# A staging buffer in two halves, and group-by-group releases with another TensorE order in a state scan

## The edit

The stage buffer of `ssm_input` becomes two halves of four tiles, stored in turn (pieces of 256 bytes in DRAM where they were 512), and a half is freed when its own store has landed. In `ssm_scan` the semaphore `batch_done` is gone: a table `O` is rewritten when the output of its own group, two batches before, is in PSUM. The copy of a group's input weights into `z` moves from VectorE to ScalarE. In TensorE's order the first two `inside` products of a batch stand at its levels 0 and 1 (they stood at levels 5 and 6), and the preparation of the next batch at levels 2 to 6 (it stood at 0 to 4).

```diff
 def ssm_input(...):
-    BLK = 8
+    BLK = 4
...
-        stage = core.sb(ctx, "a_stage", [P, G, BLK * CH])
+        stage = core.sb(ctx, "a_stage", [P, 2, G, BLK * CH])
...
-            pool.sem_inc(stage_free, 1)
+            pool.sem_inc(stage_free, 2)
             for n in range(NT // BLK):
                 later.run(pool, PARTS * n // (NT // BLK), PARTS * (n + 1) // (NT // BLK))
                 pool.wait_ge(blk_ready, BLK * n + BLK)
-                pool.dma_start(u_view[n], stage[:]).then_inc(blk_stored, 16)
-                if n + 1 < NT // BLK:
-                    pool.wait_ge(blk_stored, 16 * n + 16)
+                pool.dma_start(u_view[n ^ 1], stage[:, n % 2, :, :]).then_inc(blk_stored[n % 2], 16)
+                if n >= 1:
+                    pool.wait_ge(blk_stored[(n - 1) % 2], 16 * ((n - 1) // 2) + 16)
                     pool.sem_inc(stage_free, 1)
...
 def ssm_scan(...):
             def table_p(i, s, g):
...
-                dve.tensor_single_scalar(z[g][:, g * LANES:g * LANES + CH], tab.b1[:, gs, :].squeeze(1), 1.0, ALU.mult) \
-                   .then_inc(b_ready, 1)
...
             def table_o(i, s, g):
...
+                dve.wait_ge(y_psum, n + 1)
...
-            def prepare(i, s, wait):
-
+            def prepare(i, s):
                 table_p(i, s, 0)
                 table_p(i, s, 1)
-                if wait is not None:
-                    dve.wait_ge(batch_done, wait)
                 table_o(i, s, 0)
...
         def _(act):
...
                 act.activation(uT[s][g][:], pU[:], ACT.Copy).then_inc(ut_out, 1)
+                act.wait_ge(k_psum, 2 * i + s)
+                act.activation(z[g][:, g * LANES:g * LANES + CH], tab.b1[:, bass.ds(n, 1), :].squeeze(1), ACT.Copy) \
+                   .then_inc(b_ready, 1)
...
-                act.wait_ge(batch_done, b + 1)
...
-                        act.wait_ge(batch_done, 2 * ii + ss)
                     for k in range(LEVELS):
                         copy(i, s, k)
-                        if k < BG and not (last and s == 1):
-                            prepare(ii, ss, k)
+                        if 2 <= k < 2 + BG and not (last and s == 1):
+                            prepare(ii, ss, k - 2)
...
         def _(pe):
-            pe.sem_inc(batch_done, 1)
+            pe.sem_inc(y_psum, 2 * BG)
...
                     for k in range(LEVELS):
-                        if more and k < BG:
-                            turned(ii, ss, k)
-                        if more and 0 < k <= BG:
-                            inner(ii, ss, k - 1)
-                        if k >= LEVELS - 2:
-                            inside(i, s, k - LEVELS + 2)
+                        if k < 2:
+                            inside(i, s, k)
+                        if more and 2 <= k < 2 + BG:
+                            turned(ii, ss, k - 2)
+                        if more and 2 < k <= 2 + BG:
+                            inner(ii, ss, k - 3)
                         scan(i, s, k)
...
-                    b = 2 * i + s
-                    pe.wait_ge(y_psum, BG * b + BG)
-                    pe.sem_inc(batch_done, 1)
```

More of the change, by code:

```diff
@@ L303, in ssm_input @@
     mm, ev = core.sem("a_product", 2), core.sem("a_evacuated", 2)
-    blk_ready, blk_stored = core.sem("a_block_ready"), core.sem("a_block_stored")
+    blk_ready, blk_stored = core.sem("a_block_ready"), core.sem("a_block_stored", 2)
     stage_free = core.sem("a_stage_free")
@@ L325, in ssm_input @@
         pU = [core.ps(ctx, f"a_pU{s}", [P, 2, HALF]) for s in range(2)]
-        stage_v = stage[:].rearrange("p g (t f) -> p g t f", f=CH)
+        stage_v = stage[:].rearrange("p h g (t f) -> p h g t f", f=CH)
         def piece(w, q):
@@ L368, in _ @@
             pool.sem_inc(part_ready, 1)
-            pool.wait_ge(blk_stored, 16 * (NT // BLK))
+            pool.wait_ge(blk_stored[1], 16 * (NT // BLK // 2))
         @block.vector
@@ L474, in evacuate @@
                     act.wait_ge(mm[s], 2 * i + n + 3)
-                    act.activation(stage_v[:, n * 32:n * 32 + 32, bass.ds(BLK - 1 - t % BLK, 1), :].squeeze(2),
+                    act.activation(stage_v[:, bass.ds(t // BLK % 2, 1), n * 32:n * 32 + 32, bass.ds(BLK - 1 - t % BLK, 1), :].squeeze(3).squeeze(1),
                                    pU[s][:, n, :].rearrange("p (g f) -> p g f", f=CH), ACT.Copy) \
@@ L706, in ssm_scan @@
     y_psum, y_out, y_st = core.sem("s_y_in_psum"), core.sem("s_y_out"), core.sem("s_y_stored")
-    batch_done = core.sem("s_batch_done")
     vstep, ostep, tab_o = core.sem("s_dve_step"), core.sem("s_dve_step_o"), core.sem("s_table_o")
@@ L860, in prepare @@
                 out_k(i, s)
-            prepare(0, 0, None)
+            prepare(0, 0)
             def body(i, first, last):
@@ L867, in body @@
                         ii, ss = at(i, s, 1)
-                        prepare(ii, ss, 2 * ii + ss)
+                        prepare(ii, ss)
             pairs(dve, NB // 2, body)
@@ L872, in _ @@
         def _(act):
+            act.wait_ge(zeroed, BG + 2)
             act.sem_inc(ut_out, 1)
@@ L903, in gelu @@
                 for g in range(BG):
-                    act.wait_ge(y_psum, number(i, s, g) + 1)
+                    act.wait_ge(y_psum, number(i, s, g) + 2 * BG + 1)
                     q = (s * BG + g) * CH
```

## The program it belongs to

```python
u = (h @ w_in).astype(f32)
...
def chunk_step(carry, u_blk):
    h_re, h_im = carry
    bu_re = jnp.einsum('btgk,gpk->btgp', u_blk, bb_re)
    bu_im = jnp.einsum('btgk,gpk->btgp', u_blk, bb_im)
    A_re, A_im, S_re, S_im = lax.associative_scan(
        _complex_affine_combine, (a_re, a_im, bu_re, bu_im), axis=1)
    ...
    y = (jnp.einsum('btgp,gkp->btgk', st_re, cr)
         - jnp.einsum('btgp,gkp->btgk', st_im, ci))
...
y = ys.transpose(1, 0, 2, 3, 4).reshape(bsz, seq, SSM_WIDTH) + d_skip.astype(f32) * u
y = jax.nn.gelu(y).astype(h.dtype)
```

## The kernel as it stood

| | us |
|---|---|
| median of three runs | 6899.11 |
| the profiled execution | 6898.08 |
| its span | 6896.5 |
| busy in the span: TensorE | 6242.9 (91%) |
| VectorE | 3347.1 (49%) |
| ScalarE | 2050.2 (30%) |
| GpSimd | 1723.2 (25%) |
| busy of 50 us, 850 to 900 us (scan): TensorE | 41.06 |
| VectorE | 27.65 |
| ScalarE | 20.00 |

### Profiler output for the unedited kernel

One profiled execution on the slowest core, in us unless ns is written; L12 is line 12 of the kernel. 1 busy time (PEld: TensorE's weight loads), 2 busy tenths in 40 slices (PEclk: granted clock), 3 DMA queues, 4 the chain that ended last, 5 costly groups with the idle time before them and its releaser, 6 DMA issues. The chain is left out here.

```text
span 6896.5 us, 88183 instructions
## 1 busy us (share of the span) xinstructions
PE 6242.9 (91%) x29593; PEld 5117.9 (74%) x29594; DVE 3347.1 (49%) x4781; ACT 2050.2 (30%) x3301; POOL 1723.2 (25%) x1493
## 2 busy tenths in 40 slices
PE   5996877999996999999997999998996799999994
PEld 3774555788875888888886888886775688888883
DVE  5446674444336564555544322223445654556554
ACT  1113443222222343444425300001111233444434
POOL 4362221676003222222220000000001222222222
PEclk8998999999998999999998999998998999999997
DMA  4333222543224675676746444343333465677766
GB/s 149 119 108 100 87 85 83 194 148 134 76 76 137 202 219 168 206 215 197 218 118 208 176 175 162 137 146 134 130 131 122 143 186 168 193 222 237 216 201 243
DMA packets 530812, 1098.30 MB, mean 159 GB/s; under 512 B 49150, under 2 KB 127054, under 8 KB 530714
## 3 DMA queue, kind: packets, MB, share of 16 engines
q1 hardware_dynamic: 418816, 806.11, 34.0%
q0 software_dynamic: 77936, 274.13, 15.5%
q10 hardware_dynamic: 33964, 16.83, 0.8%
HBM read 835.18 MB, written 261.78 MB: 159 GB/s over the span
## 5 line engine op out<-in xcount | busy, mean ns | idle before, releaser
L127 PE MATMUL conv_p<-conv_x_lo,conv_w_hi 128*128 128x512 f32 x1536 | 601.3, 391 | 0.0
L128 PE MATMUL conv_p<-conv_x_hi,conv_w_lo 128*128 128x512 f32 x1536 | 598.6, 390 | 0.0
L129 PE MATMUL conv_p<-conv_x_hi,conv_w_hi 128*128 128x512 f32 x1536 | 598.5, 390 | 0.0
L1844 DVE SCALAR_TENSOR_TENSOR m_o<-m_pO,m_weight_of,m_gate 128x512 f32<-128x512 f32 x320 | 237.2, 747 | 723.5 <-PE m_pO L1564 396.1
L1811 DVE TENSOR_TENSOR m_w_lo<-m_w_raw,m_w_hi 128x1024 fp32r<-128x1024 f32 x496 | 577.6, 1214 | 0.0
L1619 ACT ACTIVATE m_xT_hi<-m_pX 128x512 fp32r<-128x512 f32 x320 | 191.6, 599 | 1152.6 <-PE m_pB L129 994.2
L127 PE MATMUL m_pA<-m_w_lo,m_xT_hi 128*128 128x512 f32 x1280 | 517.0, 404 | 5.7 <-DVE m_xT_lo L1822 5.7
L1560 PE MATMUL m_pO<-m_w_lo,m_hT_hi 128*128 128x512 f32 x1280 | 512.8, 401 | 0.5 <-ACT m_hT_hi L1624 0.5
L1607 ACT ACTIVATE m_w_hi<-m_w_raw 128x1024 fp32r<-128x1024 f32 x512 | 505.4, 1053 | 0.0
L129 PE MATMUL m_pA<-m_w_hi,m_xT_hi 128*128 128x512 f32 x1280 | 502.9, 393 | 0.0
L128 PE MATMUL m_pA<-m_w_hi,m_xT_lo 128*128 128x512 f32 x1280 | 499.9, 391 | 0.0
(11 more groups left out here) (388 smaller groups left out, 12684.5 us busy)
## 6 DMA issues: line engine op xcount, KB each, us to landing
m_w_raw<-in_moe_w_dram SPq DMA_DIRECT2D x384, 1024.0 KB, 7.0
conv_x_hi<-hT_hi SPq DMA_DIRECT2D x24, 2048.0 KB, 8.6
conv_x_lo<-hT_lo SPq DMA_DIRECT2D x24, 2048.0 KB, 13.3
glu_ada<-in_ada_w_dram POOLq DMA_DIRECT2D x96, 256.0 KB, 3.2
a_x<-in_x_dram SPq DMA_DIRECT2D x32, 512.0 KB, 3.6
a_ada<-in_ada_w_dram POOLq DMA_DIRECT2D x64, 256.0 KB, 3.1
u<-a_stage POOLq DMA_DIRECT2D x4, 4096.0 KB, 19.3
s_u<-u SPq DMA_DIRECT2D x64, 256.0 KB, 2.7
```

The source lines that it names most:

```text
L127: pe.matmul(out, lh, rl, start=start, stop=False)
L128: pe.matmul(out, ll, rh, start=False, stop=False)
L129: return pe.matmul(out, lh, rh, start=False, stop=stop)
L1844: dve.scalar_tensor_tensor(out=ob[:, n, :], in0=pO[:, n, :], scalar=wslot[:, bass.ds(tile_, 1)], in1=gate2[:, n, :], op0=ALU.mult, op1=ALU ...
```

## Expected

TensorE was taken to bound the input product, and VectorE's then TensorE's stretch in series each scan batch. From 6899 us, 20 and 36 us go: 6843, say 6845 us, 8 in 10 between 6820 and 6874.

## Timing with the edit

New time over old: 1.0074, so slower.

The kernel after takes 6949.92 us (median, 6946.3 to 6954.93), against 6898.7 us before: a ratio of 1.0074, 95% interval 1.0057 to 1.0092. It is slower. The profiled executions have spans of 6947.3 us and 6896.5 us, 50.8 us apart.

What follows compares the result with a forecast made beforehand.

Steps and rivals of the forecast that it cites:

- the input product wins about 20 us: Input product: two half-size buffers cover each store with four tiles, removing three TensorE stalls of about 6.7 us each.
- two stretches in series: Scan: a 38.79 us batch is VectorE's 20.2 us, then TensorE's 18.5 us; the new order doesn't overlap them.
- 3.4 us a batch: Scan, VectorE's stretch: two 0.94 us copies, 0.3 us of the first output table and about 1.2 us of the second go.
- about 1.2 us for the second output table: Scan, VectorE: the second table's add (1.48 us, 0.71 alone) no longer runs beside GpSimd's next terms.
- 1.9 us for the copies into z: Scan: two 0.94 us copies into s_z leave VectorE's stretch for ScalarE.
- waited for by perhaps 1 us: Scan, first block product: about 12 us after the copy, its loads issued up to 10.1 us after; perhaps 1 us waited.
- The first batch had been forecast to lose some 8 us: Scan: the first batch's block products can't wait behind the preparation, losing some 8 us; the last wins about as much.
- The rival named: Scan: block matrices' store and reload land 5 us later at every batch, giving 6919 us; slower had chance 0.03.
- The 36 us: Scan: net win of 2.4 us a batch, 15 times, after perhaps 1 us of wait is given back.

## Review

### Why the prediction was wrong

**The cause.** In the new order the first block product of a batch (a product with its block-Toeplitz matrices) stands right behind the outputs of the batch before, and its matrices have only just been sent to DRAM and back. TensorE waits for their loads in each of the 16 batches, 75.8 us in all, and runs the product behind the wait mostly at half the clock: of the 16, 15 take 3.9 to 4.6 us instead of 2.3, 31.8 us more in all. That is 107.6 us. With the loads taken early from other data, which removes just this wait, the scan fell from 719.4 to 608.7 us; with the order put back, so that the loads have 32 us to land, it fell to 615.8 us.

**That the input product wins about 20 us:** the right mechanism, sized a little small. With the two halves alone the kernel took 6873.52 us, 25.8 us less. The 20 us are the three waits of TensorE in the kernel before (6.4, 6.8 and 6.7 us). Behind them its clock was granted at 0.50 to 0.53 (246 to 250, 350 to 354 and 452 to 456 us), where the kernel after shows 1.00 in every stretch from 200 to 500 us. This fits the other 6 us; no run tested it alone. Here the Trainium skill bears on a row: "DMA: Bandwidth & Descriptors", section Specifications, asks for pieces of 512 bytes or more for the full rate. The trace agrees that 256-byte pieces are slower for their bytes: a store of 2048 KB took 14.0 us where one of 4096 KB took 19.2 us (the stores differ in size too, so a fixed part of each may share in this). With 47 us between two stores nothing waited for it.

**That a batch is two stretches in series, and that the new order doesn't overlap them:** right. From the last copy of a preparation (into `s_p`) to the end of the outputs TensorE took 12.1 us (811.18 to 823.28), as forecast, and VectorE's next stretch began behind that.

**That 3.4 us a batch go from VectorE's stretch, before anything is given back:** too much. From the first copy into `s_p` to the last the stretch fell from 17.9 us (823.44 to 841.30 before) to 16.5 us (838.86 to 855.34): 1.4 us, where 3.1 were forecast for this part. The about 1.2 us for the second output table came: its add took 0.71 us where it took 1.48, and the product ahead of it 0.70 where it took 1.10. The 1.9 us for the copies into z left VectorE, but 1.4 us came back, since the add into `s_pt` moved under GpSimd's work in their place: it took 1.34 and 1.45 us where it took 0.68 before. Most of a copy's 0.94 us had been the same wait. In the kernel before, the copies that start at 827.92 and 835.14 end 0.04 and 0.03 us after a GpSimd product (828.82 and 836.05); with GpSimd idle, at 808.63, the same copy took 0.17 us. The Trainium skill, "SBUF — State Buffer", section SBUF: two separate sides, has GpSimd and a VectorE instruction with two inputs in SBUF take a shared pair of ports in turn, for a whole instruction. The trace agrees: the adds end at 843.63 and 850.78, both about 0.54 us after the GpSimd product that runs beside them (843.09 and 850.23).

**That the loads of the block matrices would be waited for by perhaps 1 us:** this is the step that failed. The forecast took the end of the issue, 10.1 us after the copy, and by its 1 us of wait left the loads about 3 us more to land. The issue ended as forecast (821.23, 10.1 us after the copy at 811.18), but the product started at 828.39, 7.2 us after that. In another batch of the same trace the loads went out at 775.26 and the waiting product started at 784.47, 9.2 us later; 1.05 MB moved in that time, at 100 to 200 GB/s in most of it, where a store of y moved at over 300. The issue had ended at 777.73, and bytes moved until 783.8. The four loads thus shared a rate, and didn't each land a fixed time after their own issue; and the program's one wait ahead of the product is for all four. Why the rate was no higher stays open, and a wait for the first load alone was not tried. The wait was 3.7 to 5.5 us in 14 of the 16 batches, 11.8 us in the first and 1.8 us in the last. The first batch had been forecast to lose some 8 us, and the last to win as much: from the first group products (`s_pK`) to the second took 41.5 us where it took 27.5 before, and from the last to the end of the scan 41.1 us where it took 44.0.

**What was left out:** that a wait on TensorE's path costs more than its length. The clock was granted at 0.50 for the product behind a wait of 5.11 us, which took 4.63 us instead of 2.32. With 3.66 us of useless transposes put into the wait, the wait fell to 1.03 us, the same product took 2.4 us and the whole kernel 30.6 us less. The Trainium skill, "TensorE: Matmul & The Clock Gate", Part 1, says that the clock falls to 1.2 GHz when the engine idles and comes back with activity; the trace agrees, 0.50 after 5.11 us of idle and 1.00 with the idle filled. The kernel before had such a stretch too (0.50 from 836 to 840 us), but there VectorE set the pace: the copy that follows (840.61) waited for VectorE's own table, not for TensorE.

**The rival named:** that the store and reload would land 5 us later than thought, 6919 us. It was the right mechanism, given too low a chance, and its price lacked the clock: the wait was mostly 2.7 to 4.5 us longer than the 1 us allowed, and some 2 us a batch came on top. (The price counts 2.7 us a batch; by the forecast's own terms it is 2.6, the 5 us less the 2.4 won.)

**How good the rest was:** with the order put back, so that nothing waits for the loads, the kernel took 6844.04 us, next to the 6845 us forecast. That is partly luck. The halves won 25.8 us for 20, the scan 29.3 us (645.1 to 615.8) for 36, and the two misses cancel. The 36 us had 1 us of wait a batch in them; with no wait at all 3.4 us a batch were forecast, and 1.8 came (38.1 to 36.3), or 2.0 with the new order and the loads taken early (36.1).

### What to carry to other kernels

Before a consumer is moved forward in an in-order engine's program, measure how long its operand takes from the last write to landing, store and reload and all, and count the work that is left between them; here 12 us of work stood against 17 us until the operand was back. For several loads issued together, count their bytes at the rate that the trace shows, not one load's latency after the last issue. A wait on TensorE's own path had two prices here, the idle time and the slower clock behind it. And before an instruction's time is counted as won, look whether it is work or a wait: a copy of 0.94 us was 0.17 us of work, and the wait in it passed to the next instruction.

### What the runs showed of the hardware that was not expected

- A reload of 1 MB in pieces of 2 KB, four loads at once from SyncE's queue, took 9.2 us from the first issue to the product that waits for all four. In the same trace a single load of 256 KB (`s_u`) landed in 2.6 us (median).
- An idle wait of 3.72 us on TensorE was followed by a product at half the clock (granted 0.50 from 612.4 to 617.0 us; 4.6 us for 2.3); behind the one wait of 1.8 us it took 2.39 us, at 1.00.
- Most of the gain of taking the copies into z off VectorE was undone by what moved in their place: the add into `s_pt` went from a median of 0.68 us to 1.02 us over the scan, with nothing of its own changed.
